# A chunk of w_ada holds shift and scale of two channel tiles, and the first projections run pair by pair

**Profiler page.** The page is one execution under the profiler, slowest core; times in us unless marked ns, Lnnn a source line. Parts: engine busy times, 40 slices in busy tenths (PEclk is TensorE's granted clock), DMA queues, the critical chain, the costliest instruction groups (busy, mean ns, idle before and its releaser), DMA issues.

```text
span 939.1 us, 13346 instructions; the slowest of 8 cores (929.1 to 939.1 us)
## 1 busy us (share of the span) xinstructions
PE 874.3 (93%) x4888; PEld 738.8 (79%) x4888; DVE 614.3 (65%) x1164; ACT 390.5 (42%) x711; POOL 376.2 (40%) x211
## 2 busy tenths in 40 slices
PE   0378999999999999999999999999999999899995
PEld 0357877877877877877877898888888799899995
DVE  4876785558766768776666733774775764745744
ACT  2446744443433442433442443433524523535551
POOL 1653775412224412223310573361561551534672
PEclk9678999999999999999999999999999999999998
DMA  9889966599986798886745456365464469486461
GB/s 263 270 259 329 287 216 230 158 281 319 304 262 228 246 296 310 304 287 222 233 148 181 136 177 227 115 188 191 134 206 155 146 204 313 146 265 214 130 224 45
DMA packets 63376, 207.63 MB, mean 221 GB/s; under 512 B 6192, under 2 KB 15696, under 8 KB 61776
## 3 DMA queue, kind: packets, MB, share of 16 engines
q1 hardware_dynamic: 54944, 202.56, 66.4%
q10 hardware_dynamic: 8368, 4.23, 1.7%
HBM read 165.83 MB, written 40.93 MB: 220 GB/s over the span
## 4 chain that ended last, share of the span: by engine, by line
PE 82%; DVE 8%; DMA 5%; ACT 2%; issue 2%; POOL 1%; SPq 1%; DVEq 0%; ACTq 0%
PE ubank L634 21%; PE ubank L636 20%; PE ubank L635 20%; PE bank_o L703 5%; DMA w_raw<-w_tiles 4%; PE bank_x L689 3%; PE ubank L735 2%; PE ubank L733 2%; PE ubank L734 2%; PE bank_y L801 1%; DVE th L1346 1%; DMA xn<-x 1%; PE bank_y L604 1%; DVE conv L1474 1%; PE bank_o L796 1%
## 5 line engine op out<-in xcount | busy, mean ns | idle before, releaser
L634 PE MATMUL ubank<-h_hi,w_hi 128*128 128x512 f32 (+3 forms) x944 | 347.1, 368 | 1.8 <-DVE conv L1509 1.5
L636 PE MATMUL ubank<-h_hi,w_lo 128*128 128x512 f32 (+3 forms) x944 | 336.9, 357 | 0.0
L635 PE MATMUL ubank<-h_lo,w_hi 128*128 128x512 f32 (+3 forms) x944 | 336.1, 356 | 0.0
L1908 POOL TENSOR_TENSOR w_lo<-w_raw,w_hi 128x1024 fp32r<-128x1024 f32 x88 | 210.6, 2404 | 262.3 <-ACT w_hi L960 262.2
L634 PEld LDWEIGHTS ubank<-h_hi,w_hi 128*128 128x128 f32 x944 | 178.7, 189 | 28.6 <-issue 3.1
L635 PEld LDWEIGHTS ubank<-h_lo,w_hi 128*128 128x128 f32 x944 | 178.9, 189 | 25.9 <-issue 2.6
L636 PEld LDWEIGHTS ubank<-h_hi,w_lo 128*128 128x128 f32 x944 | 178.5, 189 | 26.2
L1474 DVE SCALAR_TENSOR_TENSOR conv<-ubank,prm,conv 128x509 f32<-128x509 f32 (+2 forms) x192 | 143.7, 749 | 38.2 <-ACT hist L1115 31.9
L1110 ACT ACTIVATE conv<-ubank,prm 128x512 f32<-128x512 f32 x64 | 49.8, 778 | 206.3 <-PE ubank L636 206.3
L1918 POOL TENSOR_TENSOR pre_lo<-pre_raw,pre_hi 128x1024 fp32r<-128x1024 f32 x18 | 43.3, 2407 | 148.6 <-ACT pre_hi L969 148.6
L960 ACT ACTIVATE w_hi<-w_raw 128x1024 fp32r<-128x1024 f32 x88 | 92.1, 1054 | 25.1 <-DMA w_raw<-w_tiles 16.1
(11 more groups left out here) (239 smaller groups left out, 1317.1 us busy)
## 6 DMA issues: line engine op xcount, KB each, us to landing
w_raw<-w_tiles SPq DMA_DIRECT2D x88, 512.0 KB, 3.9
w_hi<-w_parts SPq DMA_DIRECT2D x78, 512.0 KB, 5.9
w_lo<-w_parts SPq DMA_DIRECT2D x78, 512.0 KB, 7.1
ada_w<-w_ada SPq DMA_DIRECT2D x12, 1024.0 KB, 17.4
w_parts<-w_hi SPq DMA_DIRECT2D x20, 512.0 KB, 4.0
w_parts<-w_lo SPq DMA_DIRECT2D x20, 512.0 KB, 5.5
pre_raw<-w_tiles SPq DMA_DIRECT2D x18, 512.0 KB, 5.3
w_parts<-pre_hi SPq DMA_DIRECT2D x18, 512.0 KB, 8.5
```

Source lines behind the costliest of these rows:

```text
L634: pe.matmul(out_ap, a_hi, m_hi, start=first, stop=False)
L635: pe.matmul(out_ap, a_hi, m_lo, start=False, stop=False)
L636: return pe.matmul(out_ap, a_lo, m_hi, start=False, stop=last)
L1908: pool.tensor_tensor(w_lo[:, l % SLOTS, 0:n], w_raw[:, l % SLOTS, 0:n], w_hi[:, l % SLOTS, 0:n].bitcast(F32), ALU.subtract).then_inc(*lo_r ...
```

**Old kernel.**

| what | value |
| --- | --- |
| measured time, median of 3 runs | 939.94 us |
| the profiled execution's own time | 940.87 us |
| its span on the slowest core (core 4) | 939.1 us |
| spans of the 8 cores | 929.1 to 939.1 us |
| mean granted TensorE clock of the cores | 0.976 to 0.997 |
| PE busy | 874.3 us, 93% |
| DVE busy | 614.3 us, 65% |
| ACT busy | 390.5 us, 42% |
| POOL busy | 376.2 us, 40% |
| PE's share of the chain that ended last | 82% |
| split of one weight tile: ACT w_hi, then POOL w_lo, mean | 1054 ns, 2404 ns |
| granted clock from 30 to 50 us | 0.50 |

**Task.**

```python
shift, scale, gate = jnp.split(jax.nn.silu(c) @ w_ada + b_ada, 3, axis=-1)    # w_ada: 1024 x 3072
h = standardize(x) * (1.0 + scale[:, None, :]) + shift[:, None, :]            # x: 2048 x 1024
q, k, v, g_attn, z, xbc, dt_raw, g_merge = split_columns(h @ w_in, IN_WIDTHS)
y_attn = sliding_window_sink_attention(q, k, v, sinks) * jax.nn.silu(g_attn)
y_ssd = mamba2_ssd_branch(z, xbc, dt_raw, conv_w, conv_b, dt_bias, a_log, d_skip, norm_w)
g_a, g_s = jnp.split(jax.nn.sigmoid(g_merge + b_merge), N_BRANCHES, axis=-1)
out = (g_a * (y_attn @ w_br_attn) + g_s * (y_ssd @ w_br_ssd)) @ w_out
return standardize(ALPHA * x + gate[:, None, :] * out) * ln_g + ln_b
```

**Patch.** The host reorders the columns of w_ada: chunk i (0 to 3) now holds shift and scale of channel tiles 2i and 2i + 1. The chunks are loaded in four parts each, x in four transfers of 128 rows. Loads of the first weights stand between the chunks; the loads of block 1's x and of the two gate chunks (4 and 5), which stood before the load of tile 3's weights, stand after the loads of tile 4's and tile 5's. Of a chunk's eight rows VectorE sums six, in PSUM, and TensorE multiplies two by silu(c) directly; ScalarE and GpSimd no longer scale and add rows. ScalarE standardizes two of the four row tiles of block 0's x. When a chunk is summed, its pair of channel tiles of h is finished (ScalarE writes h_hi, too), and dt and the first two, later three, tiles are multiplied with that pair. The handling of dt, the transposes of tiles 0 and 1 and the work on the gate chunks move later.

```diff
-GATE_ROWS = {1: range(0, 2), 2: range(2, 5), 3: range(5, 8), 4: range(8, 12), 5: range(12, 16)}
-GATE_SUMS = {2: range(0, 2), 3: range(2, 5), 4: range(5, 7), 5: range(7, 9), 6: range(9, 11), 7: range(11, 14)}
-
-TAKE_DT = [2] + [1] * (NB - 2) + [0]
+GATE_ROWS = {3: range(0, 3), 4: range(3, 6), 5: range(6, 9), 6: range(9, 12), 7: range(12, 16)}
+GATE_SUMS = {4: range(0, 2), 5: range(2, 5), 6: range(5, 8), 7: range(8, 11), 8: range(11, 14)}
+
+
+
+STAGED = 3
+
+TAKE_DT = [STAGED + 1] + [1] * (NB - 2) + [0]
...
-
+
+
+ADA_PE = (0, 4)
+ADA_DVE = (1, 2, 3, 5, 6, 7)
 
 def turning(n):
 
-    key = due(n, 3 if TILES[n][1] == LAST and TILES[n][3] == 3 else 2)
-    if key and (key[3] == 1 or key[1] == LAST and TILES[n][3] == 2):
-        return None
-    return key
+    if n == STAGED:
+        return []
+    keys = [due(m, 3 if TILES[m][1] == LAST and TILES[m][3] == 3 else 2) for m in ((n - 1, n) if n == STAGED + 1 else (n,))]
+    return [key for key in keys if key and key[3] != 1 and not (key[1] == LAST and TILES[n][3] == 2)]
...
             def load_x(b):
-                sp.dma_start(xn[:, :, :], x[T * b:T * b + T, :].rearrange("(t p) d -> p t d", p=P)
-                             ).then_inc(*x_landed.done())
+                for tt in range(NT):
+                    row = T * b + P * tt
+                    sp.dma_start(xn[:, tt, :], x[row:row + P, :]).then_inc(*x_landed[tt].done())
 
             def load_ada(n):
-                for half in range(2):
-                    rows = slice(KT // 2 * half, KT // 2 * (half + 1))
+                parts = len(ada_landed[n])
+                for part in range(parts):
+                    rows = slice(KT // parts * part, KT // parts * (part + 1))
                     sp.dma_start(ada_w[n][:, rows, :], w_ada[n].rearrange("p (k n) -> p k n", n=T)[:, rows, :]
-                                 ).then_inc(ada_landed[n][half], 16)
+                                 ).then_inc(ada_landed[n][part], 16)
...
-            for n in ADA_ORDER[0:3]:
+            load_ada(0)
+            load(0)
+            for n in range(1, STAGED + 1):
+                load(n)
                 load_ada(n)
-            load(0)
-            load_ada(ADA_ORDER[3])
-            for l in range(1, NL):
+            for l in range(STAGED + 1, NL):
                 store(l - STORE_LAG)
                 load(l)
-                if l == 3:
-
-                    sp.wait_ge(ada_sum, 3)
-                    sp.wait_ge(ada_summed, 3)
-                    for n in ADA_ORDER[4:6]:
+                if l == STAGED + 2:
+
+                    sp.wait_ge(*ht_filled.at(KT))
+                    load_x(1)
+                if l == STAGED + 3:
+
+                    sp.wait_ge(ada_sum, 4)
+                    sp.wait_ge(ada_summed, 4)
+                    for n in (4, 5):
...
-                if key[0] == "x" and key[2:] == (0, 3) and key[1] < LAST:
+                if key[0] == "x" and key[2:] == (0, 3) and 0 < key[1] < LAST:
...
+            def ada_rows(i):
+
+
+                for k in ADA_PE:
+                    pe.wait_ge(ada_landed[i][k // 2], 16)
+                pe.wait_ge(*ada_taken.at(i))
+                for t in range(4):
+                    for k in ADA_PE:
+                        pe.matmul(bank_o[:, 8 * i + t:8 * i + t + 1], ada_w[i][:, k, P * t:P * t + P],
+                                  silu_c[:, k:k + 1], start=(k == ADA_PE[0]), stop=(k == ADA_PE[-1]))
+
             def ada_turn(i):
 
-                n = ADA_ORDER[i]
+                ada_rows(i)
                 pe.wait_ge(ada_sum, i + 1)
-                ada_sums(ubank[3 - n % 2], 4 * n, th[:, i % 2, :])
-
-
-            pe.wait_ge(const_landed, 48)
-            pe.wait_ge(*xn_ready.at(NT))
-            for k in range(4):
-                turn_h(0, k, sbank[k])
-            for i in range(3):
-                ada_turn(i)
-            for k in range(4, KT):
-
-                pe.wait_ge(*hf_ready.at(2 * (k - 3)))
-                turn_h(0, k, sbank[k % 4])
-            ada_turn(3)
+                ada_sums(bank_o, 8 * i + 4, th[:, i % 2, :])
+
+            def first_turn(k):
+
+
+                if k >= 3:
+                    pe.wait_ge(*hf_ready.at(2 * (k - 2)))
+                turn_h(0, k, sbank[k % 3])
...
-            def project(key, b, lo):
-
-                bank = bank_for(key)[:, lo:T] if key[0] == "x" else bank_for(key)[:, 0:T - lo]
+            def project(key, b, lo, rows=range(KT)):
+
+                if rows[0]:
+                    bank = ubank[UNIT[key] % UBANKS][:, lo:T]
+                else:
+                    bank = bank_for(key)[:, lo:T] if key[0] == "x" else bank_for(key)[:, 0:T - lo]
                 hi, low = split_slot(LOAD[key], P)
-                for k in range(KT):
+                for k in rows:
                     mm = three(bank, hi[:, k, :], low[:, k, :], h_hi[b % 2][:, k, lo:T], h_lo[b % 2][:, k, lo:T],
                                k == 0, k == KT - 1)
-                mm.then_inc(*unit_filled.done())
-
-            def project_dt(b):
-
-                bank = bank_for(("dt", b))[0:2 * NH, :]
+                if rows[-1] == KT - 1:
+                    mm.then_inc(*unit_filled.done())
...
+            pair = lambda i: range(2 * i, 2 * i + 2)
+            pe.wait_ge(const_landed, 48)
+            pe.wait_ge(setup_dve, 1)
+            pe.wait_ge(*xact_ready.at(1))
+            pe.wait_ge(*xn_ready.at(NT))
+            for k in range(3):
+                first_turn(k)
+            ada_turn(0)
+            first_turn(3)
+            first_turn(4)
+            project_dt(0, pair(0))
+            project(TILES[0], 0, 0, pair(0))
+            ada_turn(1)
+            project(TILES[1], 0, 0, pair(0))
+            first_turn(5)
+            first_turn(6)
+            project_dt(0, pair(1))
+            for tile in TILES[0:2]:
+                project(tile, 0, 0, pair(1))
+            ada_turn(2)
+            first_turn(7)
+            project_dt(0, pair(2))
+            for tile in TILES[0:2]:
+                project(tile, 0, 0, pair(2))
+            ada_turn(3)
+            project(TILES[2], 0, 0, range(6))
+            project_dt(0, pair(3))
+            for tile in TILES[0:3]:
+                project(tile, 0, 0, pair(3))
+
             for b in range(NB):
                 for p, key in enumerate(block_tiles(b)):
                     n = TILE[key]
                     g, t = key[2:]
 
-                    project(key, b, OWN0 - 4 if t == 1 else 0)
-                    if turning(n):
-                        turn(turning(n))
+                    if n >= STAGED:
+                        project(key, b, OWN0 - 4 if t == 1 else 0)
+                    if b == 0 and p == TAKE_DT[b]:
+                        turn_dt(b)
+                    for tile in turning(n):
+                        turn(tile)
...
+            act.wait_ge(*xbias_ready.at(1))
+            for tt in (2, 3):
+                ins = act.activation(xn[:, tt, :], xn[:, tt, :], ACT.Identity, scale=rstd[:, 0, tt:tt + 1],
+                                     bias=nmr[:, tt:tt + 1])
+            ins.then_inc(*xact_ready.done())
             split(0)
             split(1)
-            act.wait_ge(setup_dve, 8)
-            for k in range(4, KT):
-                h_full(0, k, sbank[k % 4])
-            for l in range(2, AHEAD):
-                split(l)
+            for i in range(4):
+                act.wait_ge(*adam_ready.at(i + 1))
+                for k in (2 * i, 2 * i + 1):
+                    h_full(0, k, sbank[k % 3])
+                    act.wait_ge(*hf_ready.at(2 * k + 2))
+                    act.activation(h_hi[0][:, k, :], hf[:, k % 2, :], ACT.Copy).then_inc(*hhi_ready.done())
+                if i < 2:
+                    split(2 + i)
...
             def ada_chunk(i, a=0, b=KT):
 
...
+
+
+                part, last = ubank[3][:, :], th[:, i % 2, :]
                 if i >= 2 and a == 0:
 
                     dve.wait_ge(ada_summed, i - 1)
-                rows = ADA_DVE[i][a:b]
-                for k in rows:
-                    dve.wait_ge(ada_landed[n][k // 4], 16)
-                    if k == ADA_DVE[i][0]:
-                        ins = dve.tensor_scalar(partial, ada_w[n][:, k, :], silu_c[:, k:k + 1], None, ALU.mult)
+                for k in ADA_DVE[a:b]:
+                    dve.wait_ge(ada_landed[i][k // 2], 16)
+                    if k == ADA_DVE[0]:
+                        if i:
+                            dve.wait_ge(ada_sum, i)
+                        ins = dve.tensor_scalar(part, ada_w[i][:, k, :], silu_c[:, k:k + 1], None, ALU.mult)
                     else:
                         dve.wait_ge(ada_chain, ada_links[0])
-                        ins = dve.scalar_tensor_tensor(partial, ada_w[n][:, k, :], silu_c[:, k:k + 1], partial,
-                                                       ALU.mult, ALU.add)
-                    ins.then_inc(ada_chain, 1)
-                    ada_links[0] += 1
...
-
```

(179 more changed lines are left out.)

17 lines of the change are left out of this document (removed).

**Effect.** The edit cost 2.4% of the run time.

The changed kernel takes 960.8 us (median; 958.05 to 963.14) beside 938.3 us for the kernel before (937.55 to 939.94): ratio 1.0235, 95% interval 1.0194 to 1.0277. The profiled execution's own time is 959.45 us, its slowest core is core 7 with a span of 957.6 us. Medians and ratios in this document leave out the slow runs, in which some cores had a lower granted clock than the others: a few single ones (992.17 us of the kernel before, 1067.44 and 987.14 us of two experiments) and three of the four with dt's last pair first, whose cores 6 and 7 had a mean clock of 0.94 to 0.95.

What follows compares the result with a forecast made beforehand. TensorE was taken to bound the steady state, transfers the start; 17 us gained at tile 6, less 2 to 3 us for half clock and 1 us for VectorE's order, gave 13 to 14 us: 926.5 us, 918 to 934 us.

Steps and rivals of the forecast that it cites:

- TensorE bounds the steady state, and time lost at the start is lost at the end: Whole kernel: TensorE sets the pace in steady state, so any time it loses at the start reaches the end.
- The hole from 44 to 49.5 us is removed: Transfer queue at the start: the stop goes, as tile 3's load no longer stands behind the gate chunks.
- Dt and tiles 0 to 2 end near 60 us: TensorE's start: 88 multiplications, 20 to 38 us of work, start near 30 us and end near 60 us.
- the queue waits 3 to 6 us for slots: Transfer queue up to tile 6's weights: 3 to 6 us of waiting for slots, on top of 83 us.
- three quarters of the 88 products of dt and tiles 0 to 2: TensorE's start: this share of the multiplications comes before the last chunk is summed, near 49 us.
- Tile 6's weights land at 86 to 89 us: Transfer queue: some 25 MB are moved by then; after 3.5 us of splitting, tile 6 starts near 91 us instead of 108.
- The rate of 322 GB/s: Transfer queue outside its idle slices: the speed at which some 25 MB move, after 5.5 us of slow start.
- TensorE then waits some 12 us, right ahead of tile 6, while tiles 3 to 5 are done by 78 us: TensorE before tile 6: it stands some 12 us and restarts at half clock, giving back 2 to 3 us.
- The way to the other side: Start: half clock and VectorE's six rows per chunk delay dt and tile 6's weights, 942 us; slower by over 2%: 0.03.
- 1 us for VectorE's more crowded order: VectorE at the start: its more crowded order takes 1 us off the 17 us gained.

**Why the prediction was wrong.**

The kernel became 22 us slower (960.8 against 938.3 us), where 926.5 us were forecast.

**The main cause: loads that need no slot were moved from where the queue had time for them to where they delay urgent weights, and ScalarE, which splits the weights three tiles ahead, stops there with everything behind it.** The change moved the loads of block 1's x (2.1 MB) and of the two gate chunks (4.2 MB) from ahead of tile 3's weights to behind tile 4's and tile 5's. The load of tile 4's weights has to wait for dt's slot, so the queue stood from 50 to 70 us (7 and 1 GB/s), and the 6.3 MB followed ahead of tile 6's weights. ScalarE stood 16.0 us at their split, up to 108.25 us; tile 4, projected by 96 us, was taken up at 111.06 us, and TensorE stood 18.4 us before it could transpose tile 2 and go on to tile 5. This move alone, made in the old kernel, took it from 939.7 to 955.8 us (ratio 1.016 [1.013, 1.019]), with the same near-empty queue (65, 108 and 118 GB/s in the three 10 us windows from 40 to 70 us). With the gate chunks alone moved ahead of tile 4's weights, the changed kernel took 950.3 us instead of 960.8.

**The second cause: the staged start brings dt's work on ScalarE and VectorE, and their order, into TensorE's way.** With the gate chunks early, tile 0's tanh and gate put ahead of dt's softplus gave 3.1 us more (950.3 to 947.2 us), and VectorE's taking dt's token weights ahead of tile 4's convolution another 3.6 us (947.2 to 943.6 us). With all three the ratio is 1.002 [0.999, 1.0051]. These steps were made one on the other, and at different times, and are no sum of independent parts: the first swap gave only 2.0 us while the weights were late.

The two causes don't add up either. The staged start with the loads in their old place took 955.5 us (ratio 1.016), so it costs as much alone as the late place does alone, and both together cost 22 us, not 32. In that run tile 3's weights (82.2 us) stopped ScalarE for 7.6 us ahead of dt's softplus and tile 0's tanh, and TensorE, done with tiles 1 and 2 early, stood 15.6 us. The early start of dt and three tiles brought the end forward in none of the orders that were run.

Point by point:

- *TensorE bounds the steady state, and time lost at the start is lost at the end.* Right: from tile 10 on both kernels keep one pace (35.2 us for five tiles in both), and the 17.9 us by which the slowest core is late there (161.35 against 143.48 us) are 18.5 us at its end (957.6 against 939.1 us).
- *The hole from 44 to 49.5 us is removed.* Right, and worth nothing: a longer one opened. From 50 to 70 us the queue moved 7 and then 1 GB/s, since the next load needs dt's slot and the loads that need none stood behind it.
- *Dt and tiles 0 to 2 end near 60 us; the queue waits 3 to 6 us for slots.* **This is the step that failed first.** Dt ended at 71.1 us, tile 2 at 75.2 us, and the queue stood some 20 us. The sum took the chunks' arrival as the pace of the pairs. Their pace was a round through four engines: TensorE's sums of a chunk began at 33.6, 46.6 and 60.1 us, 13 us apart. VectorE had added the last chunk's rows by 54.4 us; TensorE took its sums up at 60.1 us, since 16 products of the pair before, most of them at 0.43 us, stood ahead in its order. The forecast had the last chunk summed near 49 us; it was at 63.1 us. It also had three quarters of the 88 products of dt and tiles 0 to 2 ahead of that sum; in the changed kernel's order it is 48 of 88, as tile 2's first 18 stand behind it and ahead of dt's last four, and the 40 left took from 63.0 to 75.2 us. The products themselves took some 28 us together, within the 20 to 38 us of the forecast; their order and the waits between the pairs were missed.
- *Tile 6's weights land at 86 to 89 us.* They landed at 108.25 us: 20 us of standing queue, which the forecast had as 3 to 6. The rate of 322 GB/s was slightly high, too: outside the hole and the first two slices the old kernel's queue averages 310 GB/s up to 110 us, 3 us more for 25 MB.
- *TensorE then waits some 12 us, right ahead of tile 6, while tiles 3 to 5 are done by 78 us.* **The second step that failed.** The weights were counted as needed only at their own product. ScalarE needs them three tiles sooner, so the wait fell on tile 4's convolution and with it ahead of tile 5, whose weights had been split since 92 us. Tile 5's projection ended at 124.2 us. By the Trainium skill (TensorE: Matmul & The Clock Gate, the section Architectural detail: the array is 16× 32×32, not 1× 128×128) ScalarE and VectorE take their queues strictly in order; the trace agrees, as tile 4's bias at 111.06 us came after the split at 108.25 us though its bank had been ready since 96 us.
- *The way to the other side: half clock and VectorE's rows delay dt past 70 us, tile 6's weights come past 108 us, 942 us.* This is nearly what happened (71.1 and 108.25 us), though not by VectorE's rows, which were added by 54.4 us while their sums waited for TensorE. But it was priced 19 us too low, since it left out that the loss falls on tile 5 by way of ScalarE, and was given 3 chances in 100 to cost over 2%.
- *1 us for VectorE's more crowded order.* Undersized: dt's softplus and token weights, now in the thick of tiles 0 to 4, cost 3.1 and 3.6 us once the weights came in time.

What stays open: what the place of block 1's x costs apart from that of the gate chunks, as it stayed late in every run but the one with both in their old place; and why, with all three edits, the slowest core still lost 4.5 us against the kernel before between the ends of tiles 5 and 10 (40.4 against 35.9 us), at a granted clock of 0.92 against 1.00. Dt's last pair put ahead of tile 2 issued the load of tile 4's weights 2.7 to 3.8 us earlier and gained nothing (959.9 us). No run held the clock up between the pairs.

**What to carry to other kernels.**

Where one in-order engine prepares work several steps ahead, a late load is felt that many steps earlier, so read when each load is *first waited for*, and by which engine, not when its data is used. A load's place in a single queue is a cost of its own: ask of each entry which slot it waits for, when that slot comes free, what could have been moved meanwhile, and what urgent load stands behind it. And when work is split into stages that pass through several engines, price the round trip of one stage, with what stands ahead of it on each engine, not the arrival of its data.

**What the runs showed of the hardware that was not expected.**

- A queue that is held by one wait leaves all 16 engines idle, whatever is ready behind: DMA share 0.02 and 0.00 from 50 to 70 us. The Trainium skill (DMA: Bandwidth & Descriptors, the section Anatomy of one DMA — SWDGE (gpsimd) path) has it that a wait is done by the sequencer that issues, not by the DMA engines; the trace agrees, with SyncE's next issue at 71.08 us, right behind dt's last product.
- Issuing took longer when much was queued: in the changed kernel one store's issue took 4.35 us at 82.1 us, right behind the 4.2 MB of the gate chunks, and the load behind it 4.17 us; the store's issue at 112.1 us took 0.44 us.

```profile
81.25 0.83 SPq L556 DMA_DIRECT2D w_parts<-w_hi  x1
82.12 4.35 SPq L556 DMA_DIRECT2D w_parts<-w_lo  x1
86.57 4.17 SPq L535 DMA_DIRECT2D w_raw<-w_tiles  x1
```

- A staged start keeps TensorE at work but not at its full clock: the granted clock was 0.73, 0.93, 0.75, 0.56 and 0.66 in the five 10 us windows from 20 to 70 us, so the lower level of 1.2 GHz held for a good part of them, with 5 to 10 us of matmuls in each. The kernel before, with 3.3 to 4.0 us of matmuls in each of the first four of these windows and 9.6 in the last, had 1.00, 0.50, 0.50, 0.67 and 0.79.
